# Stick-breaking attention: the order of pair, output copy and weights on VectorE

### What does this kernel compute?

```python
def _sb_block(q, k, v, q_pos, k_pos):
    z = jnp.einsum("bqhd,bkhd->bhqk", q, k).astype(jnp.float32) * (HEAD_DIM ** -0.5)
    causal = k_pos[None, :] < q_pos[:, None]
    log_keep = jnp.where(causal, jax.nn.log_sigmoid(-z), 0.0)
    rev = lax.cumsum(log_keep, axis=3, reverse=True)
    after = jnp.concatenate([rev[..., 1:], jnp.zeros_like(rev[..., :1])], axis=-1)
    w = jnp.where(causal, jnp.exp(jax.nn.log_sigmoid(z) + after), 0.0)
    return jnp.einsum("bhqk,bkhd->bqhd", w.astype(v.dtype), v)
```

### What was edited?

In VectorE's step, the pair of unit n is made ahead of the output copy of unit n - 5 and the weights of unit n - 3, instead of behind them. The posts stay in front.

```diff
@@ -1561,12 +1561,12 @@
                     dve_post(B, *slots[n - 2])
                 if n in fslots:
                     dve_post(B, *fslots[n])
+                if n < NU:
+                    dve_pair(n)
                 if 0 <= n - 5 < NU:
                     dve_output(n - 5)
                 if 0 <= n - 3 < NU:
                     dve_weights(n - 3)
-                if n < NU:
-                    dve_pair(n)
```

### What did one profiled run look like?

One profiled execution on the slowest core, in us unless ns is written; L12 is line 12 of the kernel. 1 busy time (PEld: TensorE's weight loads), 2 busy tenths in 40 slices (PEclk: granted clock), 3 DMA queues, 4 the chain that ended last, 5 costly groups with the idle time before them and its releaser, 6 DMA issues.

```text
span 2414.2 us, 39850 instructions; the slowest of 8 cores (2397.9 to 2414.2 us)
## 1 busy us (share of the span) xinstructions
PE 1983.7 (82%) x10590; PEld 798.3 (33%) x10590; DVE 1855.5 (77%) x2940; ACT 1759.7 (73%) x2455; POOL 188.3 (8%) x314
## 2 busy tenths in 40 slices
PE   3668999999957777799986779999687999945895
PEld 1334444444422322233331223333222333312453
DVE  2569998999828898898779898978898997764312
ACT  2568898888728878888876899888688998832321
POOL 2112222222230000000000000000000000000000
PEclk9889999999976799799998989999898999968898
DMA  7975669765569958532333422333332223045332
GB/s 149 194 161 191 215 192 249 229 196 167 164 195 218 134 146 195 142 114 101 112 107 110 161 88 90 105 108 107 116 122 82 103 79 136 23 156 173 119 145 83
DMA packets 113911, 342.67 MB, mean 142 GB/s; under 512 B 31792, under 2 KB 37952, under 8 KB 96928
## 3 DMA queue, kind: packets, MB, share of 16 engines
q1 hardware_dynamic: 92464, 252.13, 32.2%
q0 software_dynamic: 21232, 87.99, 17.1%
HBM read 299.94 MB, written 100.16 MB: 166 GB/s over the span
## 4 chain that ended last, share of the span: by engine, by line
PE 47%; DVE 25%; issue 11%; DMA 8%; ACT 7%; DVEq 1%; POOL 1%; SPq 0%; ACTq 0%; POOLq 0%
PE psum L1278 10%; PE psum L1263 5%; DVE sb_ww L1110 5%; ACT sb_ee L1062 4%; PE psum L658 4%; DVE sb_ee L1095 4%; PE psum L378 4%; PE psum L408 3%; DVE sb_ee L1089 3%; PE psum L450 3%; PE psum L1002 3%; DVE sb_fb L1092 2%; PE psum L1052 2%; PE psum L1026 2%; PE psum L648 2%
## 5 line engine op out<-in xcount | busy, mean ns | idle before, releaser
L1062 ACT ACTIVATE sb_ee<-psum 128x1024 bf16<-128x1024 f32 (+3 forms) x650 | 589.1, 907 | 30.0 <-PE psum L1006 26.4
L1075 ACT ACTIVATE sb_lb<-sb_pp 128x1024 bf16<-128x1024 bf16 (+3 forms) x325 | 306.5, 943 | 114.5 <-DVE sb_pp L1100 109.6
L1002 PE MATMUL psum<-sb_qt,sb_kv 64*128 64x512 bf16 (+3 forms) x1280 | 243.3, 374 | 160.9 <-ACT sb_ee L1062 135.5
L1083 ACT ACTIVATE sb_ab<-psum 128x1024 bf16<-128x1024 f32 (+3 forms) x325 | 294.5, 906 | 30.1 <-PE psum L1016 28.7
L1110 DVE TENSOR_TENSOR sb_ww<-sb_ee,sb_ab 128x2048 bf16<-128x2048 bf16 x229 | 279.4, 1220 | 12.4 <-ACT sb_ab L1083 9.5
L1089 DVE TENSOR_SCALAR sb_ee<-sb_ee 128x2048 bf16<-128x2048 bf16 (+3 forms) x325 | 198.3, 610 | 84.8 <-ACT sb_ee L1062 84.0
L1100 DVE TENSOR_TENSOR sb_pp<-sb_ee 128x1024 bf16<-128x1024 bf16 (+3 forms) x325 | 199.4, 613 | 35.9 <-DVE sb_ee L1095 2.8
L1095 DVE TENSOR_TENSOR sb_ee<-sb_fb,sb_ee 128x1024 bf16<-128x1024 bf16 (+3 forms) x325 | 199.4, 614 | 34.6 <-DVE sb_fb L1092 0.9
L1052 PE MATMUL psum<-sb_ww,sb_kv 128*64 128x512 bf16 (+3 forms) x1280 | 194.7, 386 | 37.5 <-DVE sb_ww L1110 21.1
L1002 PEld LDWEIGHTS psum<-sb_qt,sb_kv 64*128 64x128 bf16 x1280 | 69.9, 94 | 425.1 <-issue 423.2
L1016 PE MATMUL psum<-sb_lb,sb_ntri 128*128 128x512 bf16 (+3 forms) x650 | 193.7, 383 | 0.2
(11 more groups left out here) (198 smaller groups left out, 2859.7 us busy)
## 6 DMA issues: line engine op xcount, KB each, us to landing
sb_wsa<-WP_d SPq DMA_DIRECT2D x60, 1024.0 KB, 5.2
sb_kv<-KV_d SPq DMA_DIRECT2D x160, 256.0 KB, 2.7
sb_xin<-xT SPq DMA_DIRECT2D x32, 1024.0 KB, 7.0
sb_wgt<-WG_d SPq DMA_DIRECT2D x40, 512.0 KB, 9.5
WP_d<-wp POOLq DMA_DIRECT2D x20, 1024.0 KB, 14.9
sb_wst<-WP_d SPq DMA_DIRECT2D x20, 1024.0 KB, 6.0
G_d<-sb_gst POOLq DMA_DIRECT2D x32, 512.0 KB, 5.9
sb_gina<-G_d SPq DMA_DIRECT2D x24, 512.0 KB, 4.9
```

The costliest lines, as they stand in the source:

```text
L1002: ins = T.matmul(ZZ[g][:, h2, lo:512], lhsT=kv[i % NK][hb:hb + 64, 0, k0:k0 + 255:2], rhs=qt[M % 2][hb:hb + 64, hp, lo:512], start=True, s ...
L1062: A.activation(out=ee[n % NE][:, g, :, lo:512], in_=ZZ[g][:, :, lo:512], func=AF.Exp).then_inc(a_e.h, a_e.up((n, g)))
L1075: A.activation(out=lb[n % 3][:, :, lo:512], in_=pp[n % 2][:, :, lo:512], func=AF.Ln, bias=1.0).then_inc(a_l.h, a_l.up(n))
L1083: A.activation(out=ab[n % 2][:, :, lo:512], in_=XX[:, :, lo:512], func=AF.Exp).then_inc(a_x.h, a_x.up(n))
```

### How long did it take before?

| | |
|---|---|
| time, median of 3 runs (lowest to highest) | 2597.23 us (2454.26 to 2634.32) |
| profiled execution: its time, and span of its slowest core | 2415.51 us, 2414.2 us |
| spans of the 8 cores | 2397.9 to 2414.2 us |
| granted TensorE clock, mean of each core | 0.920 to 0.925 |
| busy: TensorE / VectorE / ScalarE | 1983.7 / 1855.5 / 1759.7 us |
| weights product in the trace, first to last start | 726.4 to 2140.3 us |
| TensorE values product, last start | 2142.0 us |

### What was expected?

The prediction took no single engine to bound the attention, with TensorE waiting mostly for ScalarE and VectorE. Terms of +30, +30 and -5 gave +55 us on a 2597 us median: 2652 us, range 2490 to 2725 us.

### Did it help?

The kernel now needs 6.2% more time.

| | before | after |
|---|---|---|
| time, median (lowest to highest) | 2569.16 us (2454.26 to 2634.32, 4 runs) | 2569.79 us (2568.49 to 2571.92, 4 runs) |
| profiled execution: its time, span of its slowest core | 2415.51, 2414.2 us | 2571.92, 2570.6 us |
| busy TensorE / VectorE / ScalarE | 1983.7 / 1855.5 / 1759.7 us | 2018.3 / 1862.3 / 1772.3 us |
| granted TensorE clock, mean of each core | 0.920 to 0.925 | 0.904 to 0.909 |
| first to last values product | 728.5 to 2142.0 us | 727.7 to 2296.7 us |

The change made the kernel slower: ratio of the time after to the time before 1.0621, 95% interval 1.0605 to 1.0638. The two medians look alike only because most timings of the kernel before fell into executions with a slower clock on some cores, which the ratio leaves out; without them it takes about 2415 to 2440 us.

The account below looks back on a forecast made before the run.

Parts of the forecast that it names:

- no engine owns the attention: Whole span: TensorE busy 82%, VectorE 77%, ScalarE 73%; attention takes 1416 of 2414 us, no engine owning it.
- the change frees nothing worth having: VectorE's step: no work removed, pairs come no more often; at most 8.8 us idle ahead of the weights comes back.
- The strongest counter-case: ScalarE's logarithm: earlier pair recovers most of 101.5 us waiting, perhaps 60 on path: 2537 us; over 2% faster given 0.12.
- the slack of 3.8 us: Between weights and TensorE's values product: weights behind a pair of about 2.8 us use it up, causing small stalls.
- the term made of it: Small stalls where VectorE trails: 0.1 us on each of 325 units, about 30 us.
- The run ends: Output copy at 16 run ends releases the values product 2.3 us later: 37 us, of which 30 counted.

### Why was the prediction wrong?

The prediction had the direction right and the size wrong: slower by 55 us, or 2%, where the change cost 6.2%, about 150 us.

Main cause. The weights now come one pair later, and TensorE's values product, which stands ahead of the sums, the scores and the piece of the later layer (the post) in program order, waits for them. Delayed scores delay the exponential, the exponential delays the pair, and the pair delays the next weights: a loop over two units instead of three. In the trace after it is 9.57 us long, so 4.79 us a unit. Wherever the same post, of eight matmuls, lies between two weights products of full width, their median distance was 4.47 us before, when VectorE's work set it, and is 4.78 us after. With the output copy put back in front and only the weights behind the pair, the kernel was 3.6% slower. With the pair last, as before, and the weights one unit later, it was 9.5% slower. That run had more against it than the loop (VectorE's post inside it, and 73.1 us of waits of the exponentials for their buffers), but it shows that the loss does not need the pair's early place, only late weights.

The steps, one by one:

- That no engine owns the attention was right for the span as a whole (82, 77 and 73% busy), but not stretch by stretch: in the stretches read, the chain of the kernel before ran on VectorE almost alone where the post was one of eight matmuls (4.47 us a unit) and on TensorE where it was one of eleven (4.65 us). That the change frees nothing worth having was right: the logarithm's total wait for the pair fell from about 110 to 31 us, and the time did not follow.
- The strongest counter-case, that this saved wait would make the kernel faster, failed for the same reason: ScalarE's saved wait came back as waits for TensorE, 169 us ahead of the stick's exponential against 29 us before.
- That the slack of 3.8 us between the weights and their values product would be gone was right: in the trace after, values products waited 209 times for weights, 245 us in all. The step that failed is the term made of it: 0.1 us on each of 325 units, 30 us. With only the weights behind the pair the loss was 3.6%, about 87 us (0.0358 times 2425). The slack was read in one direction, from the weights to their reader, and the way back from the reader to the next weights was never added up. That way holds TensorE's post of 1.83 us and ScalarE's post of 0.60 us, neither of which has anything to do with attention except its place in the program. Moving ScalarE's post behind the exponential, which by program order takes both out of the loop, brought the changed kernel from 6.2% to 1.6% slower, and made the kernel before only 1.3% faster.
- The run ends were put at 2.3 us each, the length of the pair that the output copy now has to wait out, and 30 us of it were counted. The mechanism was right and the term half the size. Putting the copy back in front of the pair gave back 2.6 points, about 64 us, 3.8 us at each of 17 ends; putting it alone behind the pair cost 2.4 to 2.5%, by two timings. At a run end in the trace after, the pair itself first waited 1.41 us for its exponential, and TensorE stood still 4.33 us.
- Together: 3.6 and 2.5 points, measured apart, against 6.2 for the change.
- The time in microseconds lay within the stated range, but that was luck: the forecast was laid on a median of 2597 us, while the comparison stands on about 2420 us. As a ratio the forecast was 1.02 and the result 1.062.

Part of the loss is the clock. TensorE's busy time rose by 34.6 us for the same matmuls, at a mean granted clock of 0.904 to 0.909 against 0.920 to 0.925. How much of it lies on the path was not isolated.

### What carries over to other kernels?

When stages of a pipeline are moved against each other on one engine, follow the path from the delayed result through every engine's program order back to the next such result, add it up, and divide by the number of units that it spans. The slack at one reader tells only when the wait begins, not what it costs. Look in that path for unrelated work, such as a post between two exponentials: here, moving one such operation out took back 4.6 of the 6.2 points lost, where the same edit was worth 1.3 points to the kernel before. And look at copies that release a single buffer: here, one that stood behind about 2.3 us of other work at 17 places in 325 units cost about 2.5% of the kernel.

### What did the runs show of the hardware?

A TensorE wait of this kind has a second price. These are windows of the changed kernel around one run end, where TensorE stood still 4.33 us, from about 1548.0 to 1552.3 us, for the output copy. Their columns are busy time and count of TensorE, its weight loads, VectorE, ScalarE, GpSimd, then the granted clock, DMA share and GB/s.

```profile
1545.00:1550.00 5.00, 3.00 (x20) 1.24 (x18) 3.17 (x10) 3.16 (x6) 0.00 (x0) 1.00 0.62 213
1550.00:1555.00 5.00, 2.67 (x13) 1.09 (x14) 2.97 (x7) 0.94 (x2) 0.00 (x0) 0.72 0.12 49
```

And two posts of the same eight matmuls, the first before that wait and the second behind it:

```profile
1545.84 1.89 PE L1263 MATMUL psum<-sb_mxa,sb_wsa 128*128 128x512 bf16 x8
...
1553.88 2.71 PE L1263 MATMUL psum<-sb_mxa,sb_wsa 128*128 128x512 bf16 x8
```

The granted clock was at full speed, 2.4 GHz, in the five microseconds that hold the last matmuls ahead of the wait and its first 2 us. In the next five, which hold the rest of the wait and the matmuls right behind it, the mean was 0.72, so part of them ran at the lower level, 1.2 GHz. The eight matmuls took 0.82 us longer. The Trainium skill, page "TensorE: Matmul & The Clock Gate", section "What's actually happening", calls the slow clock the default that activity releases, with these two levels; the trace agrees, with 0.72 after the wait and 1.00 again from 1560 us on.
